# Two SwiGLU feed-forwards: seven half-size block products in place of eight, and w_out in a phase of its own

### Which function is being tuned?

```python
def swiglu(h, w_in, w_out):
    gu = h @ w_in
    gate, up = jnp.split(gu, 2, axis=-1)
    return (jax.nn.silu(gate) * up) @ w_out

h = rms_norm(x, ff1_pre_g[l])
x = x + 0.5 * rms_norm(swiglu(h, ff1_w_in[l], ff1_w_out[l]), ff1_post_g[l])
...
x = x + rms_norm(mixed, mix_post_g[l])
h = rms_norm(x, ff2_pre_g[l])
x = x + 0.5 * rms_norm(swiglu(h, ff2_w_in[l], ff2_w_out[l]), ff2_post_g[l])
```

### What does the change do?

The names are those of the diff. Two of the 22 column tiles (`FIRST = 2`) are still computed as before, in four units (`first`), while the second half of h is transposed. The other 20 (`NG = 20` groups, one tile of gate and one of up each) use a seven-product form for a 2 x 2 block product (rows: the two halves of the positions; inner: the two halves of the 1024 inputs; columns: gate and up). The plain form has eight block products of 12 matmuls; the form here has seven of 12 (`product`), on sums and differences of blocks:

- of h: four blocks of sums, made once a feed-forward from `hx` = hi + lo (`h_copy`, DVE) by POOL (`h_sums`, four 128 x 512 instructions for each of four position tiles), split by ACT and DVE (`sums_hi`, `sums_lo`).
- of the weights: four 128 x 512 sums for each group (`w_sums`, POOL) into `tb`, split with the two raw blocks that are used as they are (`op_round`, `op_rest`).
- the outputs are sums of products: some are accumulated by PE in the bank of an earlier product, which ACT or DVE must have read first; the others DVE adds (`group`).

The activations (`pb`) are not split and used at once but stored to DRAM (`act_d`), 256 KB for each half of each tile. When all groups are done, w_out follows as a phase (`out_steps`, `out_tile`): for each half of the positions, 22 steps k of 24 matmuls add up in all eight PSUM banks, with no adds in SBUF. Each step needs its row tile of w_out (512 KB, so w_out is loaded twice) and its activations (256 KB), both split anew (`step_round`, `step_rest`), four buffers deep. The last three steps (`LATE = 3`) are done tile by tile, so that the post-norm of tile 0 starts while the others are summed; the post-norm reads PSUM (`post_a`). The end of the first feed-forward has new hand-made orders (`MIX_PE`, `MIX_ACT`, `MIX_DVE`). All hardware loops of the feed-forwards are gone; their code is written out. The 24 small bias transfers on POOL's queue are spread over groups 2 to 7. The buffers of the feed-forwards now share one region of SBUF at given places.

The core of the diff (removed: `ff_chunk`, `ff_out`, `ff_last`, `split_row`, `y_add` and their callers):

```diff
-FPC = 2
-CHUNKS = FT // FPC
+FIRST = 2
+NG = FT - FIRST
...
+PRODS = 7 * NG
+OPS = 4 * NG
+WO_STEPS = 2 * FT
+LATE = 3
+KEPT = FT - LATE
+SPLITS = OPS + 2 * WO_STEPS
...
+        tb = at_d("tb", 0, [P, 4, HALF])
+        wr2 = at_d("wr2", 8, [P, 2, KD * P])
+        pb = at_d("pb", 16, [P, 4, HALF])
+        sf = at_d("sf", 24, [P, KD, SEQ])
+        sS_lo = at_d("sS_lo", 24, [P, KD, SEQ], F32R)
+        hx = at_d("hx", 56, [P, KD, SEQ])
+        sS_hi = at_d("sS_hi", 56, [P, KD, SEQ], F32R)
+        y = at_d("y", 56, [P, NT, D])
...
+            def ff(i, cols, rows):
+                def load_pair(g):
+                    for n in range(2):
+                        load_raw(2 * (g % 2) + n, wcols[cols + 2 * (FIRST + g) + n])
+                def load_step(m):
+                    th, k = divmod(m, FT)
+                    slot = 2 * (k % 2) + th
+                    sp.dma_start(raws[m % 4], wrows[rows + k]).then_inc(raw_loaded[m % 4], 16)
+                    sp.wait_ge(act_stored[slot], 16 * (FT // 2 * i + k // 2 + 1))
+                    sp.dma_start(tb[:, m % 4, :], act_d[k, :, th * HALF:(th + 1) * HALF]).then_inc(raw_loaded[m % 4], 16)
+                sp.wait_ge(w_lo_ready, 4 + W_FF2 * i)
+                load_pair(0)
+                if i == 1:
+                    sp.wait_ge(tr_ready, 24)
+                load_pair(1)
+                for u, (f, half) in enumerate(UNITS_FIRST):
+                    store_act(i, f, half, p_ready, 4 * i + u + 1)
+                for g in range(NG):
+                    if g < NG - 2:
+                        sp.wait_ge(op_lo, SPLITS * i + 4 * g + 4)
+                        load_pair(g + 2)
+                    elif g == NG - 1:
+                        sp.wait_ge(op_lo, SPLITS * i + OPS)
+                        for m in range(4):
+                            load_step(m)
+                    store_act(i, FIRST + g, 1, u_step, PRODS * i + 7 * g + 5)
+                    store_act(i, FIRST + g, 0, u_step, PRODS * i + 7 * g + 7)
+                for m in range(4, WO_STEPS):
+                    sp.wait_ge(op_lo, SPLITS * i + OPS + 2 * (m - 4) + 2)
+                    load_step(m)
...
+            def h_sums(i, p):
+                gp.wait_ge(hx_made, 8 * i + 4 + p + 1)
+                a, b = (slice(h * HALF + p * P, h * HALF + (p + 1) * P) for h in range(2))
+                gp.tensor_tensor(sf[:, 0:4, b], hx[:, 0:4, b], hx[:, 4:8, b], ALU.add).then_inc(s_made, 1)
+                gp.tensor_tensor(sf[:, 4:8, a], hx[:, 0:4, a], hx[:, 0:4, b], ALU.subtract).then_inc(s_made, 1)
+                gp.wait_ge(s_made, n + 1)
+                gp.tensor_tensor(sf[:, 0:4, a], sf[:, 0:4, b], hx[:, 0:4, a], ALU.subtract).then_inc(s_made, 1)
+                gp.wait_ge(s_made, n + 3)
+                gp.tensor_tensor(sf[:, 4:8, b], hx[:, 4:8, a], sf[:, 0:4, a], ALU.subtract).then_inc(s_made, 1)
...
+            def w_sums(i, g):
+                n = 4 * (NG * i + g)
+                gate, up = raws[2 * (g % 2)], raws[2 * (g % 2) + 1]
+                for q in range(2):
+                    gp.wait_ge(raw_loaded[2 * (g % 2) + q], 16 * ((FT + NG // 2) * i + g // 2 + 1))
+                if g >= 1:
+                    gp.wait_ge(op_lo, SPLITS * i + 4 * (g - 1) + 2)
+                gp.tensor_tensor(tb[:, 1, :], up[:, HALF:D], up[:, 0:HALF], ALU.subtract).then_inc(t_made, 1)
+                if g >= 1:
+                    gp.wait_ge(op_lo, SPLITS * i + 4 * (g - 1) + 3)
+                gp.tensor_tensor(tb[:, 2, :], up[:, 0:HALF], gate[:, 0:HALF], ALU.subtract).then_inc(t_made, 1)
+                gp.wait_ge(t_made, n + 2)
+                gp.tensor_tensor(tb[:, 0, :], up[:, HALF:D], tb[:, 2, :], ALU.subtract).then_inc(t_made, 1)
+                gp.wait_ge(t_made, n + 3)
+                gp.tensor_tensor(tb[:, 3, :], gate[:, HALF:D], tb[:, 0, :], ALU.subtract).then_inc(t_made, 1)
...
+            def product(bank, slot, op, r_hi, r_lo, k0, half, start):
+                for q in range(12):
+                    k, p = divmod(q, 3)
+                    w = (w_hi, w_hi, w_lo)[p]
+                    r = (r_hi, r_lo, r_hi)[p]
+                    c = op * HALF + k * P
+                    mm = pe.matmul(ps[:, bank, :], lhsT=w[:, slot, c:c + P],
+                                   rhs=r[:, k0 + k, half * HALF:(half + 1) * HALF],
+                                   start=(start and q == 0), stop=(q == 11), skip_group_check=True)
+                mm.then_inc(prod, 1)
+            def group(i, g):
+                x, y_, z = (0, 1, 2) if g % 2 == 0 else (4, 5, 6)
+                a, u, w = 3 * NG * i + 3 * g, PRODS * i + 7 * g, SPLITS * i + 4 * g
+                if g == 0:
+                    pe.wait_ge(p_ready, 4 * i + 4)
+                elif g >= 2:
+                    pe.wait_ge(a_step, a - 6 + 2)
+                    pe.wait_ge(u_step, u - 14 + 6)
+                pe.wait_ge(op_lo, w + 1)
+                product(x, 0, 0, hT_hi, hT_lo, 0, 0, True)
+                pe.wait_ge(op_lo, w + 2)
+                if g == 0:
+                    pe.wait_ge(s_lo_ready, 8 * i + 8)
+                product(y_, 1, 0, sS_hi, sS_lo, 0, 0, True)
+                pe.wait_ge(a_step, a + 1)
+                product(x, 0, 1, hT_hi, hT_lo, 4, 0, False)
+                pe.wait_ge(u_step, u + 1)
+                product(y_, 1, 1, sS_hi, sS_lo, 4, 0, False)
+                pe.wait_ge(op_lo, w + 3)
+                product(z, 2, 0, sS_hi, sS_lo, 0, 1, True)
+                pe.wait_ge(u_step, u + 2)
+                product(y_, 2, 1, hT_hi, hT_lo, 4, 1, False)
+                pe.wait_ge(op_lo, w + 4)
+                pe.wait_ge(u_step, u + 3)
+                product(z, 3, 0, sS_hi, sS_lo, 4, 1, False)
...
+            def out_steps(i, th):
+                for k in range(KEPT):
+                    m = FT * th + k
+                    pe.wait_ge(op_lo, SPLITS * i + OPS + 2 * m + 2)
+                    for t in range(4):
+                        if k == 0 and th == 1:
+                            pe.wait_ge(post_tmp, 8 * i + t + 1)
+                        elif k == 0 and t == 0:
+                            pe.wait_ge(a_step, 3 * NG * (i + 1) - 3)
+                            pe.wait_ge(u_step, PRODS * (i + 1) - 7)
+                        elif k == 0 and t == 2:
+                            pe.wait_ge(a_step, 3 * NG * (i + 1))
+                            pe.wait_ge(u_step, PRODS * (i + 1) - 1)
+                        for n in range(2):
+                            mm = ff_out(m, t, n)
+                    mm.then_inc(k_used, 1)
+                pe.wait_ge(op_lo, SPLITS * i + OPS + 2 * FT * (th + 1))
+            def out_tile(th, t, halves=(0, 1)):
+                for n in halves:
+                    for k in range(KEPT, FT):
+                        mm = ff_out(FT * th + k, t, n)
+                if halves[-1] == 1:
+                    mm.then_inc(y_done, 1)
...
+            def group(i, g):
+                x = 0 if g % 2 == 0 else 4
+                u = PRODS * i + 7 * g
+                def nxt(q, n):
+                    if g + 1 < NG:
+                        op_round(i, g + 1, q, prod, u + n)
...
-                c = CHUNKS - 1
...
+                        step_round(i, q, prod, u + n)
+                ac.wait_ge(prod, u + 1)
+                if g >= 1:
+                    ac.wait_ge(u_step, u - 2)
+                ac.activation(tmp[:, 0, :], ps[:, x, :], ACT.Copy).then_inc(a_step, 1)
+                ac.wait_ge(prod, u + 3)
+                if g >= 1:
+                    ac.wait_ge(u_step, u)
+                ac.activation(tmp[:, 3, :], ps[:, x, :], ACT.Silu).then_inc(a_step, 1)
+                nxt(0, 3)
+                nxt(1, 4)
+                nxt(2, 6)
+                ac.wait_ge(u_step, u + 4)
+                ac.activation(tmp[:, 0, :], tmp[:, 0, :], ACT.Silu).then_inc(a_step, 1)
+                nxt(3, 7)
...
+            def group(i, g):
+                y_, z = (1, 2) if g % 2 == 0 else (5, 6)
+                a, u = 3 * NG * i + 3 * g, PRODS * i + 7 * g
+                p1, u2, u3, sg = (tmp[:, j, :] for j in range(4))
+                def nxt(q):
+                    if g + 1 < NG:
+                        op_rest(i, g + 1, q)
+                    else:
+                        step_rest(i, q)
+                def stored(half):
+                    ve.wait_ge(act_stored[2 * (g % 2) + half], 16 * (FT // 2 * i + (FIRST + g) // 2))
+                ve.wait_ge(a_step, a + 1)
+                ve.wait_ge(prod, u + 2)
+                if u >= 1:
+                    ve.wait_ge(u_step, u)
+                ve.tensor_tensor(u2, p1, ps[:, y_, :], ALU.add).then_inc(u_step, 1)
+                nxt(0)
+                ve.wait_ge(prod, u + 4)
+                ve.tensor_tensor(u3, p1, ps[:, y_, :], ALU.add).then_inc(u_step, 1)
+                nxt(1)
+                ve.wait_ge(prod, u + 5)
+                ve.wait_ge(u_step, u + 2)
```

(19 more changed lines are left out.)

650 lines of the change are left out of this document (334 added, 316 removed).

### What does the profiler show before the change?

How to read it: one execution, slowest core, us unless ns; L and a number is a source line. 1 busy time by engine, 2 the same in 40 slices (tenths; PEclk the granted TensorE clock), 3 DMA queues, 4 the chain that set the end, 5 groups by cost and what they waited for, 6 DMA issues and landing times.

```text
span 2844.0 us, 34141 instructions
## 1 busy us (share of the span) xinstructions
PE 2699.7 (95%) x12998; PEld 2236.5 (79%) x12998; DVE 1319.8 (46%) x1983; ACT 842.5 (30%) x1602; POOL 274.5 (10%) x589
## 2 busy tenths in 40 slices
PE   6999999999889999999999999898989999999996
PEld 5888888888667777777788887777778888888885
DVE  4333333333656666666656564435443333333334
ACT  3111111111334444454434343333331111111111
POOL 4000000000221111111100011102010000000002
PEclk9999999999999999999999999999999999999998
DMA  5311111111331111111111122445322111111103
GB/s 171 116 44 44 44 44 44 62 49 44 105 110 45 45 44 44 44 45 45 45 43 45 38 84 105 169 148 185 111 89 67 44 44 44 44 44 62 49 29 111
DMA packets 58978, 198.62 MB, mean 70 GB/s; under 512 B 8565, under 2 KB 8597, under 8 KB 58897
## 3 DMA queue, kind: packets, MB, share of 16 engines
q1 hardware_dynamic: 35712, 121.65, 12.9%
q0 software_dynamic: 23184, 75.88, 7.8%
HBM read 168.10 MB, written 34.12 MB: 71 GB/s over the span
## 4 chain that ended last, share of the span: by engine, by line
PE 71%; issue 16%; DVE 4%; DMA 4%; POOL 3%; ACT 2%; POOLq 0%; ACTq 0%; DVEq 0%; SPq 0%
PE ps L553 45%; PE ps L582 16%; PE ps L867 3%; DMA gst<-scratch_gates_d 2%; PE ps L790 2%; PE ps L743 1%; PE ps L537 1%; PE ps L769 1%; PE ps L792 1%; POOL scratch_oa_d L423 1%; PE ps L770 1%; DVE gst L1601 0%; DVE mT_lo L1607 0%; PE ps L778 0%; ACT gst L1170 0%
## 5 line engine op out<-in xcount | busy, mean ns | idle before, releaser
L553 PE MATMUL ps<-hT_hi,w_hi 128*128 128x512 f32 x2496 | 1004.0, 402 | 37.9 <-issue 11.5
L553 PE MATMUL ps<-hT_lo,w_hi 128*128 128x512 f32 x2496 | 988.9, 396 | 0.0
L553 PE MATMUL ps<-hT_hi,w_lo 128*128 128x512 f32 x2496 | 987.8, 396 | 0.0
L553 PEld LDWEIGHTS ps<-hT_hi,w_hi 128*128 128x128 f32 x2496 | 480.9, 193 | 141.9 <-issue 29.1
L553 PEld LDWEIGHTS ps<-hT_hi,w_lo 128*128 128x128 f32 x2496 | 478.7, 192 | 103.2
L553 PEld LDWEIGHTS ps<-hT_lo,w_hi 128*128 128x128 f32 x2496 | 480.7, 193 | 97.8
L1265 DVE TENSOR_TENSOR sgp<-sgp,ps 128x512 f32<-128x512 f32 x88 | 60.5, 688 | 682.9 <-ACT sgp L937 682.9
L582 PE MATMUL ps<-r_hi,act_hi 128*128 128x512 f32 x704 | 274.5, 390 | 5.7 <-issue 2.8
L582 PE MATMUL ps<-r_hi,act_lo 128*128 128x512 f32 x704 | 274.5, 390 | 0.0
L582 PE MATMUL ps<-r_lo,act_hi 128*128 128x512 f32 x704 | 274.3, 390 | 0.0
L937 ACT ACTIVATE sgp<-ps 128x512 f32<-128x512 f32 x88 | 52.6, 598 | 736.6 <-PE ps L553 736.6
(11 more groups left out here) (170 smaller groups left out, 2791.8 us busy)
## 6 DMA issues: line engine op xcount, KB each, us to landing
w_raw<-in_wcols SPq DMA_DIRECT2D x172, 512.0 KB, 4.2
r_raw<-in_wrows SPq DMA_DIRECT2D x44, 512.0 KB, 3.7
scratch_gates_d<-gst POOLq DMA_DIRECT2D x32, 256.0 KB, 2.3
f_raw<-in_wrows SPq DMA_DIRECT2D x32, 256.0 KB, 2.7
gst<-scratch_gates_d POOLq DMA_DIRECT2D x32, 256.0 KB, 3.9
scratch_bias_d<-scratch_line_d POOLq DMA_DIRECT2D x24, 192.0 KB, 5.5
y<-in_x POOLq DMA_DIRECT2D x8, 512.0 KB, 6.5
xr<-in_x POOLq DMA_DIRECT2D x8, 512.0 KB, 4.1
```

The costliest lines, as they stand in the source:

```text
L553: mm = pe.matmul(ps[:, bank, :], lhsT=w[:, slot, k * P:(k + 1) * P], rhs=r[:, k0 + k, sl], start=(i == 0), stop=(i == 23))
```

### How fast was the old version?

| | |
|---|---|
| median of 3 runs | 2846.89 us |
| lowest and highest | 2838.73 and 2849.16 us |
| profiled execution, span from first to last instruction | 2844.0 us |
| PE busy | 2699.7 us (95%), 12998 matmuls |
| DVE, ACT, POOL busy | 1319.8, 842.5, 274.5 us |
| mean DMA rate | 70 GB/s |
| granted TensorE clock, mean | 0.971 |

### What happened to the run time?

Change in run time: -2.8%.

The changed kernel takes 2762.78 us (median of 4 runs, 2757.33 to 2768.35) against 2846.96 (2838.73 to 2849.16): ratio 0.9715, 95% interval 0.9700 to 0.9729. The forecast was 2737, with a range of 2722 to 2785: the sign and the size are right, and the gain, 84 us, is 26 short. The profiled execution of the changed kernel has a span of 2760.2 us, against the 2734.5 that the sum gave.

A forecast was written before the change was run, and what follows sets the result against it. The prediction took PE's number of matmuls to bound the feed-forward. Its terms, -109.0 - 2.4 + 3.4 + 4 + 1.5 - 3 - 4 = -109.5 us, took 2846.9 to 2737 us; range 2722 to 2785.

The forecast's parts named there:

- Term 1: Matmuls of both feed-forwards: 480 fewer at 0.2270 us each, -109.0 us.
- rival E: Products not saved: written-out code or a wait costs PE 0.3 us before each, +84, 2821 us; 2 in 100.
- Does a group keep up: Groups: DVE (9.2 us) and ACT (5.6) fit beside PE's 19.07 us; least slack 1.5 us, at product 6.
- B: Groups slip: slack at product 6 used up, 0.5 us a group, +20, 2757 us; 8 in 100.
- D: POOL becomes the bound of the groups, slower than before: with sums of 3.7 us, 2894 us; 6 in 100.
- POOL: POOL's wide sums: 1.2 us each, exclusion with some DVE instructions, no cost in the groups.
- term 2: Openings of both feed-forwards: -2.4 us for an earlier split, +3.4 ahead of the first group, +4 for late sums.
- Term 3: w_out phase: steps of 5.45 us without waiting for loads; +1.5 us for both, between halves and first loads.
- Term 4: End of the first feed-forward: PE's loss falls from 15.2 to 11.9 us, -3 us, give or take 4.
- Term 5: End of the program: last store issued about 5.3 us after PE's end instead of 9.5, -4 us.
- Rival C: w_out bound by transfers: a step's two loads run one after the other, +116, 2853 us; 4 in 100.
- A: POOL late at the openings: wide sums of 2.1 us give 2773 us, of 2.5 us 2789; 14 in 100.

The follow-up runs named there:

- e5: Changed kernel with sS_hi and sS_lo filled with copies of hT_hi and hT_lo instead of the sums; 2751.93 us (one run).
- e6: Changed kernel with hT_hi and hT_lo as moving operand of all seven products, the sums still made but not multiplied; 2736.80 us (one run).
- e9: Changed kernel with a pad of 160 bytes ahead of the feed-forward's buffer region, which then begins at 139136; 2740.06 us (one run).
- e10: Changed kernel with two small tensors (lam_p, tab) moved behind the buffer region, which then begins at 138368; 2752.06 us (one run).
- e3: Changed kernel with group 0's wait for unit 3's product moved from its first product to where PSUM bank 2 is written; 2753.92 us, ratio 0.9674.
- e2: Changed kernel with PE's hardware loop over the first three pairs of attention bodies written out; 2747.12 us, ratio 0.9643.
- e7: Kernel before the change, with PE's loop over the first three pairs of attention bodies written out; 2848.35 us, ratio 0.9995 to the kernel before.
- e11: Changed kernel with 96 increments of an unused semaphore on PE just ahead of its attention loop; 2754.62 us (one run).

### Why was the prediction right, and 26 us too low?

- **Term 1 (-109.0).** The count held: 12518 matmuls. "A product is 12 x 0.227" failed for those on sS and for the step after each change of place: 19.52 against 19.04, 0.48 x 40 = +19.2 us. This is most of the miss, and e5, e6, e9 and e10 show its cause, the place. It had rival E's form (something at each product), at 19 of its 84 us and by another mechanism. The pace of 0.2270, read over a loop with two such changes in a pass, was itself 0.0003 too slow: some -2 over the 5856 matmuls of the changed feed-forwards. This term, the largest of the sum, is the one that was mis-sized the most.
- **Does a group keep up; rivals B and D.** Right: PE is busy through ten groups, and nothing slipped.
- **POOL and term 2 (+5.0 with the lateness).** The single sum was right: 1.28 us where DVE leaves it alone (1.2 forecast). The exclusion was put only at DVE's own times; in fact both engines get longer when both have work queued: a wide sum takes 2.15 to 2.29 us beside DVE's reads, and DVE's 1.22 become 2.3, each nearly as long as the two together alone (2.5). Of the 192 wide sums 110 took 1.6 to 1.7 us. POOL ended at 80.3 and not at 79.5, a small miss. I had also left out that DVE's rests of the last sums (2.36 us) stand ahead of the `pb` product, and that PE started at 1.2 GHz behind 4.3 and 6.2 us of idle time: group 0 took 21.16 and 22.01 us (the first with a mean clock of 0.92). Gaps less a normal step are 4.42 + 6.32, the slow groups 1.64 + 2.49. The units ahead gave 1.1 and 0.9 back, of which 1.0 each at the wait for the transposed tiles (3.90 to 2.90 us from start to start, -1.2 forecast). Together +12.8 against +5.0. e5 and e3 show both halves of it: the sums' lateness, and the wait put at the wrong instruction.
- **Term 3 (+1.5).** Steps of 5.44 us without waits; the change of halves cost 0.2. Rival C fell: no step waited for a load. (The 1.2 + 0.9 + 1.3 between the halves make 3.4 and not 3.6, which changes nothing in the term.)
- **Term 4 (-3).** The excess over matmuls and transposes went from 12.1 to 5.9 us ahead of j0: -6.2, within the 4 that I gave it. (In j0 and j2 it went from 2.8 to 1.7, which is part of the middle below.) The 3.2 us stall of the earlier trace rows was in this term for the first feed-forward; the second has its twin at 2811.13 (3.18 us), which went too, and which no term held: -3.0.
- **Term 5 (-4).** -4.5; the last store is issued 5.4 us after the last matmul, as forecast (5.3).
- **No term: the middle.** +9.3 us, with 10.1 net at the two jumps back. That it does the same work isn't enough: the written-out feed-forward moved the attention's loop to where its jump back waits for instructions. e2, e7 and e11 and the packets inside the idle times show it: the price is in the changed kernel, not in the loop as such.

Together: 19.2 - 2 + 7.8 - 1.3 - 3.2 - 3.0 - 0.5 + 9.3 - 0.4 (the start) = +25.9 against the 25.7 by which the span lies over the sum. That the total came within 26 us is in part luck: 36 us of costs that no term had the size of stand against 10 of gains, and the causes of rivals A and E each came true in part.

### What carries over to other kernels?

A count of matmuls times a pace holds only where the operands lie as those lay from which the pace was read: read it for each operand, and when a stage at full occupancy and full clock is some per cent long, try another place for a buffer. Where a sum on another engine is needed by a deadline, add up the two engines that exclude each other as one, and put each wait at the first instruction that truly needs the thing. And after any change of code size, look at the loops that were not touched. Where two single runs differ, look at the granted clock of the stretch before looking for a cause in the edit.
